# Inputs of the dense tail loaded in the delta rule, and two weight blocks and four row blocks split by GpSimd there

**Profile.** One profiled execution on the slowest core, in us unless ns is written; L12 is line 12 of the kernel. 1 busy time (PEld: TensorE's weight loads), 2 busy tenths in 40 slices (PEclk: granted clock), 3 DMA queues, 4 the chain that ended last, 5 costly groups with the idle time before them and its releaser, 6 DMA issues. The chain is left out here.

```text
span 1207.8 us, 33745 instructions; the slowest of 8 cores (1197.2 to 1207.8 us)
## 1 busy us (share of the span) xinstructions
PE 1070.3 (89%) x14354; PEld 1026.4 (85%) x14354; DVE 779.8 (65%) x1550; ACT 549.6 (46%) x1127; POOL 351.9 (29%) x512
## 2 busy tenths in 40 slices
PE   5899799999998376998999989999896799999996
PEld 5899799999987266888888888888885799999996
DVE  5677767944548825766767667765654578886453
ACT  5243233235633245556555665555433454444452
POOL 0002598801965003232322323332210023331000
PEclk9899899999988687999999999999998899999998
DMA  7725552545432610100001000111202545556641
GB/s 206 208 71 129 130 174 94 121 141 149 118 94 71 152 47 2 42 23 23 23 23 42 23 22 24 33 36 31 70 4 64 203 140 177 188 179 191 182 152 37
DMA packets 124966, 115.84 MB, mean 96 GB/s; under 512 B 30464, under 2 KB 111488, under 8 KB 124800
## 3 DMA queue, kind: packets, MB, share of 16 engines
q1 hardware_dynamic: 124816, 113.68, 32.9%
HBM read 95.77 MB, written 16.71 MB: 93 GB/s over the span
## 5 line engine op out<-in xcount | busy, mean ns | idle before, releaser
L1015 PE MATMUL in_pp<-in_x_hi,in_w_hi 128*128 128x416 f32 (+1 forms) x352 | 133.3, 379 | 30.2 <-DVE in_w_lo L815 30.2
L1016 PE MATMUL in_pp<-in_x_lo,in_w_hi 128*128 128x416 f32 (+1 forms) x352 | 126.9, 360 | 0.0
L1017 PE MATMUL in_pp<-in_x_hi,in_w_lo 128*128 128x416 f32 (+1 forms) x352 | 126.5, 359 | 0.0
L1364 PE MATMUL tail_bank<-tail_xn_hi,tail_w_hi 128*128 128x264 f32 (+1 forms) x416 | 120.4, 289 | 0.0
L1364 PE MATMUL tail_bank<-tail_xn_hi,tail_w_lo 128*128 128x264 f32 (+1 forms) x416 | 118.7, 285 | 0.0
L1364 PE MATMUL tail_bank<-tail_xn_lo,tail_w_hi 128*128 128x264 f32 (+1 forms) x416 | 118.6, 285 | 0.0
L2173 PE MATMUL rw_ring<-rw_XD,rw_Dpt 64*64 64x128 f32 (+1 forms) x1584 | 93.5, 256 | 18.8 <-DVE rw_XD L1894 18.2
L2034 ACT COPY rw_XD<-rw_ring 128x256 f32<-128x256 f32 x132 | 48.7, 369 | 122.2 <-PE rw_ring L2173 118.6
L1246 DVE TENSOR_TENSOR tail_w_lo<-early_raw,tail_w_hi 128x1024 fp32r<-128x1024 f32 (+1 forms) x65 | 77.7, 1196 | 35.3 <-ACT tail_w_hi L1169 35.1
L1015 PEld LDWEIGHTS in_pp<-in_x_hi,in_w_hi 128*128 128x128 f32 x352 | 69.5, 197 | 35.1 <-DVE in_w_lo L815 21.6
L2173 PEld LDWEIGHTS rw_ring<-rw_XD,rw_Dpt 64*64 64x64 f32 x1584 | 75.2, 134 | 27.3 <-DVE rw_XD L1894 16.3
(11 more groups left out here) (414 smaller groups left out, 2951.4 us busy)
## 6 DMA issues: line engine op xcount, KB each, us to landing
home_raw<-in_w_in SPq DMA_DIRECT2D x38, 512.0 KB, 4.5
early_raw<-in_w_gate SPq DMA_DIRECT2D x22, 512.0 KB, 3.6
scratch_zr<-home_zo SPq DMA_DIRECT2D x36, 208.0 KB, 2.4
early_raw<-in_w_down SPq DMA_DIRECT2D x12, 512.0 KB, 4.6
early_raw<-in_w_val SPq DMA_DIRECT2D x11, 512.0 KB, 3.6
tail_raw<-in_w_val SPq DMA_DIRECT2D x11, 512.0 KB, 3.4
home_raw<-scratch_zr SPq DMA_DIRECT2D x7, 576.0 KB, 4.3
rw_z<-scratch_zr SPq DMA_DIRECT2D x6, 576.0 KB, 4.3
```

The costliest lines, as they stand in the source:

```text
L1015: pe.matmul(out, wh[:, k, :], of_slot(xh, x, k), start=(k == 0), stop=False)
L1016: pe.matmul(out, wh[:, k, :], of_slot(xl, x, k), start=False, stop=False)
L1017: mm = pe.matmul(out, wl[:, k, :], of_slot(xh, x, k), start=False, stop=(k == KD - 1))
L1364: mm = pe.matmul(out, l, r, start=first and k == 0 and j == 0, stop=last and k == n - 1 and j == 2)
```

**Timings so far.**

| | core 6, profiled |
|---|---|
| time of the profiled execution | 1209.56 us |
| its span, first to last instruction | 1207.8 us (cores: 1197.2 to 1207.8) |
| TensorE matmuls busy | 1070.3 us, 89% |
| VectorE busy | 779.8 us, 65% |
| ScalarE busy | 549.6 us, 46% |
| GpSimd busy | 351.9 us, 29% |
| mean granted TensorE clock | 0.957 |
| moved by DMA | 115.84 MB |

**Computes.**

```python
x = rmsnorm(h); proj = x @ w_in                       # 1024 -> 2304
y_a = s5(proj[..., :512])                             # state space half, then GELU and GLU
y_b = rwkv7(token_shift(proj[..., 512:]))             # delta-rule half, 8 heads of 64
h = h + concat(y_a, y_b) @ w_out
x2 = rmsnorm(h); up = x2 @ w_up                       # value and gate, 2816 each
conv = conv_b + causal width-3 depthwise conv(gate)
h = h + (silu(conv) * value) @ w_down
h = h + (p @ w_ple) * sigmoid(h @ w_pg)
y = rmsnorm(h)                                        # and all final states
```

**Change tried.** Loads. In the delta rule SyncE issues four blocks of w_out instead of three, behind `load(4)` instead of behind the last load, and behind `load(6)` it issues h, the parameters and the p rows. The tail's raw buffers become six: four early ones and two in `home.raw`, which the delta rule uses for z and the tail did not use. Other small tiles of the tail move into memory that the delta rule uses for its constants (`home.x0`, `home.zo`). Loads of blocks 4 to 7 wait for nothing in the tail.

Casts. Behind its last instruction of the delta rule GpSimd makes both parts of the four row blocks of `mix_a` and of blocks 0 and 1 of w_out. The tail's lists leave these out, and the counts of the semaphores are shifted (`wait_block`, `given`). `mix` gets tiles of its own instead of lying in `f`. The two constants are written in the delta rule.

```diff
--- before.py
+++ after.py
@@ -1025,17 +1025,42 @@
                         mean_square(NORM_AT[b - 1])
-NEARLY = 3
-def dense_tail(nc, ins, outs, u, yb, early, stored):
-    NSLOT, NRAW = 6, 4
+NEARLY = 4
+NCAST = 2
+TAIL_PAR = ("norm2_g", "final_g", "conv_wb", "state_conv", "has_past", "pT")
+class Early:
+    def __init__(self, e):
+        self.raw = [e.sb(f"raw{i}", [P, KD, P]) for i in range(NEARLY)]
+        self.w = [(e.sb(f"w{i}_hi", [P, KD, P], F32R), e.sb(f"w{i}_lo", [P, KD, P], F32R)) for i in range(NCAST)]
+        self.h = e.sb("h", [P, KD, OWN_W])
+        self.mix = e.sb("mix_hi", [P, KD, OWN_W], F32R), e.sb("mix_lo", [P, KD, OWN_W], F32R)
+        self.g2, self.gf = e.sb("g2", [P, KD]), e.sb("gf", [P, KD])
+        self.cw = e.sb("cw", [P, KF, CONV + 1])
+        self.st = e.sb("st", [P, KF, HALO])
+        self.past = e.sb("past", [P, 1])
+        self.pe_rows = e.sb("p_rows", [P, KP, FW])
+        self.eps, self.ones = e.sb("eps", [P, 1]), e.sb("ones", [P, P])
+        self.par = (self.g2, self.gf, self.cw, self.st, self.past, self.pe_rows)
+        self.raw_in = [e.sem(f"raw_in{i}") for i in range(NEARLY)]
+        self.par_in = e.sem("par_in")
+def rows_of_u(u, k):
+    return u[:, k, OWN_AT - FROM * L:OWN_AT - FROM * L + OWN_W]
+def dense_tail(nc, ins, outs, u, yb, home, early, stored):
+    NSLOT, NRAW = 6, NEARLY + 2
     AHEAD = NSLOT - 1
@@ -1056,32 +1081,26 @@
             return e.sb(name + "_hi", shape, F32R), e.sb(name + "_lo", shape, F32R)
-        raw = [to for to, _ in early] + [e.sb(f"raw{i}", [P, KD, P]) for i in range(NEARLY, NRAW)]
-        w = [both(f"w{i}", [P, KD, P]) for i in range(NSLOT)]
-        h = e.sb("h", [P, KD, OWN_W])
+        raw = early.raw + [home.raw[:, i] for i in range(NRAW - NEARLY)]
+        w = early.w + [both(f"w{i}", [P, KD, P]) for i in range(NCAST, NSLOT)]
+        h, mix = early.h, early.mix
         xn = both("xn", [P, KD, OWN_W])
         f = both("f", [P, KF * FW])
-        mix = [x[:, 0:KD * OWN_W].rearrange("p (k t) -> p k t", t=OWN_W) for x in f]
         f = [x[:].rearrange("p (k t) -> p k t", t=FW) for x in f]
-        pe_rows, pr = e.sb("p_rows", [P, KP, FW]), both("p", [P, KP, FW])
+        pe_rows, pr = early.pe_rows, both("p", [P, KP, FW])
         emb = e.sb("emb", [P, KD, FW])
-        sq = e.sb("sq", [P, 2, OWN_W])
-        rstd = e.sb("rstd", [P, OWN_W])
-        gbuf = e.sb("gbuf", [P, 2, GW])
-        cv, sg = e.sb("cv", [P, 2, OWN_W]), e.sb("sg", [P, 2, OWN_W])
-        sgr, fr = e.sb("sgr", [P, 2, FW]), e.sb("fr", [P, 2, FW])
-        g2, gf = e.sb("g2", [P, KD]), e.sb("gf", [P, KD])
-        cw = e.sb("cw", [P, KF, CONV + 1])
-        st = e.sb("st", [P, KF, HALO])
+        small = home.x0[:, 0:5 * 2 * OWN_W].rearrange("p (i b t) -> p i b t", i=5, b=2)
+        sq, cv, sg = [small[:, i] for i in range(3)]
+        sgr, fr = [small[:, i, :, 0:FW] for i in range(3, 5)]
+        rstd = home.zo[:, 3, 0:OWN_W]
+        gbuf = home.zo[:, 0:2, 0:GW]
+        g2, gf, cw, st, past, eps, ones = early.g2, early.gf, early.cw, early.st, early.past, early.eps, early.ones
         keep_p, keep_s = e.sb("keep_p", [P, KF, HALO]), e.sb("keep_s", [P, KF, HALO])
-        past = e.sb("past", [P, 1])
-        eps = e.sb("eps", [P, 1])
-        ones = e.sb("ones", [P, P])
         bank = [e.ps(f"bank{i}", [P, 512]) for i in range(7)]
         pa, pb, pd, pn = bank[0:2], bank[2:4], bank[4:6], bank[6]
-        raw_in = [done for _, done in early] + [e.sem(f"raw_in{i}") for i in range(NEARLY, NRAW)]
-        par_in, x_in, p_in, const_ready = e.sem("par_in"), e.sem("x_in"), e.sem("p_in"), e.sem("const_ready")
+        raw_in = early.raw_in + [e.sem(f"raw_in{i}") for i in range(NEARLY, NRAW)]
+        par_in, n_par = early.par_in, 16 * (1 + len(TAIL_PAR))
         w_hi, w_lo, block_mm = e.sem("w_hi"), e.sem("w_lo"), e.sem("block_mm")
@@ -1095,12 +1114,18 @@
             if k < KU:
-                return u[:, k, OWN_AT - FROM * L:OWN_AT - FROM * L + OWN_W]
+                return rows_of_u(u, k)
             first = OWN_AT - FULL * TB
...
             return h[:, k, HALO:]
+        def wait_block(eng, sem, i):
+            if i >= NCAST:
+                eng.wait_ge(sem, i + 1 - NCAST)
+        k_left = KU if NCAST else 0
         with nc.Block() as block:
@@ -1108,17 +1133,10 @@
                     if i >= NRAW:
-                        sp.wait_ge(w_lo, i - NRAW + 1)
+                        wait_block(sp, w_lo, i - NRAW)
                     sp.dma_start(raw[i % NRAW][:, 0:n, :], ins["w_" + name][m, :, k0:k0 + n, :]).then_inc(raw_in[i % NRAW], 16)
-                sp.dma_start(h[:], ins["xT"][:, :, OWN_AT:OWN_AT + OWN_W]).then_inc(x_in, 16)
-                for i in range(NEARLY, NRAW):
-                    load_w(i)
-                for to, name in ((g2, "norm2_g"), (gf, "final_g"), (cw, "conv_wb"), (st, "state_conv"), (past, "has_past")):
-                    sp.dma_start(to[:], ins[name]).then_inc(par_in, 16)
-                sp.dma_start(pe_rows[:], ins["pT"]).then_inc(p_in, 16)
-                for i in range(NRAW, NBLK):
+                for i in range(NEARLY, NBLK):
                     load_w(i)
@@ -1131,9 +1149,7 @@
             def _(pool):
-                pool.memset(ones[:], 1.0 / D).then_inc(const_ready, 1)
-                pool.memset(eps[:], RMS_EPS).then_inc(const_ready, 1)
-                pool.wait_ge(par_in, 16 * 5)
+                pool.wait_ge(par_in, n_par)
                 for ff in range(KF):
...
@@ -1183,12 +1197,13 @@
                     act.activation(rstd[:, 0:n], pn[:, 0:n], ACT.Sqrt, bias=eps[:, 0:1]).then_inc(rms_ready, 1)
-                weights_hi(0)
-                for k in range(KD):
+                if not NCAST:
+                    weights_hi(0)
+                for k in range(k_left, KD):
                     act.copy(mix[0][:, k, :], rows_in(k)).then_inc(mix_hi, 1)
-                for i in range(1, AHEAD):
+                for i in range(max(NCAST, 1), AHEAD):
                     weights_hi(i)
-                act.wait_ge(par_in, 16 * 5)
+                act.wait_ge(par_in, n_par)
                 for i in range(KD):
@@ -1199,7 +1214,6 @@
                         root(0)
-                        act.wait_ge(p_in, 16)
                         act.copy(pr[0][:], pe_rows[:]).then_inc(p_hi, 1)
@@ -1242,7 +1256,7 @@
                     hi, lo = w[i % NSLOT]
-                    dve.wait_ge(w_hi, i + 1)
+                    wait_block(dve, w_hi, i)
                     dve.tensor_tensor(lo[:, 0:n, :], raw[i % NRAW][:, 0:n, :], hi[:, 0:n, :].bitcast(F32), ALU.subtract).then_inc(w_lo, 1)
@@ -1291,14 +1305,14 @@
                     dve.tensor_tensor(f[1][:, ff, :], fr[:, ff % 2, :], f[0][:, ff, :].bitcast(F32), ALU.subtract).then_inc(f_lo, 1)
-                weights_lo(0)
-                for k in range(KD):
-                    dve.wait_ge(mix_hi, k + 1)
+                if not NCAST:
+                    weights_lo(0)
+                for k in range(k_left, KD):
+                    dve.wait_ge(mix_hi, k - k_left + 1)
                     dve.tensor_tensor(mix[1][:, k, :], rows_in(k), mix[0][:, k, :].bitcast(F32), ALU.subtract).then_inc(mix_lo, 1)
-                for i in range(1, AHEAD):
+                for i in range(max(NCAST, 1), AHEAD):
                     weights_lo(i)
-                dve.wait_ge(par_in, 16 * 5)
-                dve.wait_ge(x_in, 16)
+                dve.wait_ge(par_in, n_par)
                 for m in range(KD):
@@ -1348,18 +1362,16 @@
             def _(pe):
-                pe.wait_ge(const_ready, 2)
                 def parts(l, r):
                     return (l[0], r[0]), (l[0], r[1]), (l[1], r[0])
-                def product(i, out, x, cols, first=True, last=True, ready=None):
+                def product(i, out, x, cols, first=True, last=True, ready=None, given=0):
                     _, _, k0, n = BLOCKS[i]
-                    pe.wait_ge(w_lo, i + 1)
+                    wait_block(pe, w_lo, i)
                     for k in range(n):
-                        if ready is not None:
-                            pe.wait_ge(ready, k0 + k + 1)
+                        if ready is not None and k0 + k >= given:
+                            pe.wait_ge(ready, k0 + k + 1 - given)
                         for j, (l, r) in enumerate(parts([a[:, k, :] for a in w[i % NSLOT]], [a[:, k0 + k, cols] for a in x])):
@@ -1375,7 +1387,7 @@
                         pe.wait_ge(mix_ready, m - 1)
-                    product(m, pa[m % 2][:, 0:OWN_W], mix, every, ready=mix_lo if m == 0 else None)
+                    product(m, pa[m % 2][:, 0:OWN_W], mix, every, ready=mix_lo if m == 0 else None, given=k_left)
                     if m:
...
@@ -1703,8 +1715,13 @@
                     load(t)
-                for i, (to, done) in enumerate(early):
-                    sp.dma_start(to[:], ins["w_out"][i]).then_inc(done, 16)
+                    if t == 4:
+                        for i, to in enumerate(early.raw):
```

(22 more changed lines are left out.)

7 lines of the change are left out of this document (3 added, 4 removed).

**Estimate beforehand.** It took block 5's late landing, delaying TensorE's long run, as the bound: 7.5 us gained on core 6 and 6.3 on core 5 bring the slowest from 1207.8 to 1200.8, the median from 1210.31 to 1203; range 1197 to 1209.

**Effect.** The kernel now needs 1.1% less time.

The changed kernel takes 1201.39 us, the median of 11 runs (1199.53 to 1261.48); the forecast was 1203 with a range of 1197 to 1209. The ratio to the kernel before is 0.989, 95% interval 0.985 to 0.993. That ratio counts five executions of the kernel before at 1220.9 to 1221.3 us, and one of the changed kernel at 1216.71 in which two cores ran at a granted clock of 0.94, and all times and ratios behind this sentence leave such executions and the slower ones out. The changed kernel then takes 1201.0 us (mean of 9) and the kernel before 1209.1 (mean of 5): 8.1 us less, or 0.993. That, and not the 13 us of the ratio, is the gain to explain.

A forecast was written before the change was run, and what follows sets the result against it.

The forecast's parts named there:

- What bounds the start: Tail's start: TensorE idles 8.17 us until 945.98, as block 5 must be split before the first addition into h.
- Block 5's landing: Tail: block 5 lands 7.8 us into the stage, between 6.0 and 9.5, against 15.27 before on core 6.
- The bound from h's landing: Lower bound on block 5's landing: h, as large as blocks 4 and 5, took 6.0 us on core 4.
- What makes block 5 late: Tail: one of four buffers, and SyncE issuing h, block 3, five parameter tensors and the p rows ahead of it.
- TensorE's clock: First block behind the hole takes 4.56 us, not 2.99, at granted clock 0.66; this 1.6 us is paid again.
- the rival of the fast loads: Block 5 lands 6.0 us into the stage and the clock stays up: time 1200 us; chance 0.22.
- The sharing case: Four transfers share the engines, block 5 landing with the last of 2048 KB at 14.2 us: 1209 to 1210; chance 0.14.
- Core 5: Block 5's landing moves from 14.1 to 7.8 us into the stage: 6.3 us gained, end at 1200.8 us.
- GpSimd: End of delta rule: 14.4 us of added work, bounds 11.0 and 24.5, under 29.9 us of cover; cost 0.
- The wait of VectorE's one multiplication: End of delta rule: VectorE's two-input instruction at 906.76 waits for at most one GpSimd subtraction; sum unchanged.
- The first product's 3 us: Tail: TensorE starts at about 927.0, not 930.03; no gain itself, since TensorE then waits for block 5.
- the case within 1%: Measured time between 1198.2 and 1222.4 us, which a measurement can't tell from no change; chance 0.82.

The follow-up runs named there:

- The addition put first: First addition into h ahead of blocks 4 and 5: on the changed kernel 1201.6 us; on the kernel before, low parts one block behind too, 1204.7 us.
- splits alone: Changed kernel with only GpSimd's splits kept: three early blocks, four raw buffers, h, block 3, parameters and p issued in the tail; 1208.8 us.
- all together: Changed kernel with six w_out blocks loaded ahead, first addition ahead of blocks 4 and 5, and low parts one block behind high parts; 1198.1 us.
- the loads only: Changed kernel without GpSimd's splits: all loads as changed, no weight block or row block split in the delta rule; 1201.7 us.
- GpSimd three times: Changed kernel with GpSimd's added work done three times over, same results; 1206.8 us.
- the kernel before with the addition first: Kernel before, first addition ahead of blocks 4 and 5, low parts one block behind, no load or split moved; 1204.7 us.

**Why the prediction was right, and where it was off.**

- **What bounds the start.** Block 5's landing ahead of the first addition was named as the gate. The addition put first shows it, in both kernels, and the chain of the changed kernel shows it again. Right.
- **Block 5's landing**, the term that decides: 7.8 us, bounds 6.0 and 9.5. Measured 6.8 on core 6, and by the first additions less the 2.4 us from landing to addition 4.8 to 7.1 on all cores. The cores that start their tail early (919 to 922 us) get it after 5 us, those that start at 925 to 927 after 6.5 to 7. Mis-sized by 1.0 us on the slowest core. The bound from h's landing was that of a transfer with others behind and beside it.
- **What makes block 5 late.** The prediction named the buffer and what is issued ahead of block 5, but took the new landing from the time of h, as bytes. The time that SyncE needs to issue had no term of its own where the transfers come from, only where they were moved to. It was most of it: 7.31 of the 8.46 us on core 6 are the earlier issue. Six small transfers cost 4 to 5 us by the run with only the parameters in the tail. The buffer alone was not the cause: with six buffers and h in the tail nothing was gained.
- **TensorE's clock.** The loss behind the hole was counted as paid again with 1.6 us. It was: on core 6 the block took 5.20 us for 2.97, so 2.2, and 0.64 us more up to the second mean than before. On cores 0, 2, 4 and 7, with 0.8 to 1.3 us of idling, it wasn't paid, which is the rival of the fast loads; they ended at 1188.2 to 1190.1 and don't set the time. Mis-sized, and different by core.
- **The rivals on loads.** The fast case came on cores 0, 2, 4 and 7, block 5 landing 4.8 to 5.2 us into the stage, and not on those that end last. The sharing case did not come: on core 6 ScalarE's casts show blocks 4 and 5 landing 4.9 and 6.8 us into the stage, one behind the other.
- **Core 5.** Forecast 1200.8 us, measured 1196.2: 8.6 us gained by the first gate block, for 6.3, and a stage that started 2.0 us earlier (925.01), which is the execution's and not the change's.
- **GpSimd.** 11.4 us for 14.4 (bounds 11.0 and 24.5; the terms of the upper one add up to 24.7), the high part of a block 1.03 us for 1.70, the subtraction 2.35 for 2.62. Cost 0 for the stage's start, right. The wait of VectorE's one multiplication, 1.39 us, was foreseen; VectorE was idle behind it.
- **The first product's 3 us** were counted as no gain. Right: splits alone 0.999.
- **The sum.** 7.0 us for the slowest core, measured 8.2 in the profiled executions. On core 6 it was 7.5 us: 1.0 more came from the landing, 0.5 less from the clock behind the hole, and 0.3 more behind the first gate block, so that two misses in part cancel each other. The middle of the forecast, 1203 us, lies 2 us above the 1201.0 measured, and the gain of 0.7% is the case within 1%, to which it gave 0.82.

Open stays how much of h's share is its bytes and how much its issue, and what the two more buffers do by themselves; no run changed their number alone. Open is too what sets the start of the tail, which moves by up to 10 us between cores, and what the splits are worth where TensorE has no hole left; no run took them out of the one with all together.

**What to carry to other kernels.**

Where a stage starts slowly, look for the first instruction that stands behind a prefetch in an engine's list: the addition of h needed nothing of block 5 and waited for it, and one changed order gave 4.3 of the 8 us. The moved loads with their two more buffers gave all 8 by themselves, and the twelve instructions on GpSimd nothing that can be told. Of loads ahead of a prefetch, count the issues as well as the bytes: six small ones held the next one back by 2.8 us where nothing else was in flight from before, and took 5.5 us behind h. Making an engine start earlier in front of a wait that stays only turns work into idling, and on TensorE the idling can cost its clock as well.

**What the runs showed of the hardware.**

- A VectorE multiplication with two SBUF inputs took 1.77 us instead of 0.38 while a GpSimd subtraction of 2.35 us ran; it started 0.86 us into that and ended 0.28 us behind it. This is what the Trainium skill, SBUF — State Buffer, section "Who interferes with whom", says of such a pair: the second waits for the whole first. A VectorE instruction that started at 905.97 us inside the same subtraction, with one of its inputs in PSUM (`rw_ring`), took 0.42 us, as in the kernel before.
- A GpSimd copy from f32 to fp32r took 1.03 us for 128x1024, no more than ScalarE's 1.04; the subtraction of two inputs took 2.35, for VectorE's 1.23.
- In the two traces of the changed kernel, that of the loads only and that of GpSimd three times, 32 cores in all, the block behind the hole ran slow, at 1.2 GHz for a part of it, on the ten cores that had idled 2.3 to 3.2 us, and at full speed on the 22 that had idled 0.2 to 1.8 us. The idling ahead of one mean isn't all that counts: on core 2 of the kernel before with the addition first, TensorE idled 0.30 us ahead of the first mean and 1.76 us ahead of the second, and the granted clock was 0.57 from 941 to 945 us.
- SyncE's issue of a small transfer took 0.42 to 0.44 us with one weight block in flight ahead of it, and 0.52 to 1.71 us with h (1064 KB) and a block in flight (core 6 of the kernel before).
